# Nine root-mean-square norms: column and row sums in one TensorE visit, inverse root by Ln and Exp on ScalarE

### What is the reference?

```python
def rmsnorm(x, g):                       # x: (tokens, 1024)
    y = x * rsqrt(mean(x * x, axis=-1) + 1e-6)
    return y * g

# first block, two layers:  x = x + rmsnorm(mixer(rmsnorm(x) @ w_in) @ w_out)
# second block, layer 0:    h = h + even_mixer(rmsnorm(h));  h = h + conv_ffn(rmsnorm(h))
# second block, layer 1:    h = h + odd_mixer(rmsnorm(h));   h = h + conv_ffn(rmsnorm(h))
# output:                   rmsnorm(h)
```

### What does the change do?

`pe_sums` now multiplies the squares by a whole matrix of ones, which gives every partition the sums of all tokens; where the norm is also needed by rows, it makes the column sums in the same visit. ScalarE turns both into the inverse root by Ln and Exp, and `dve_diagonal`, `pe_spread` and `act_spread` are gone. The second panel's high part is made behind two squares instead of eight. The sums are placed later: in the middle of the third tile, or behind it; in the odd stage behind tile 3 instead of tile 1, with five PSUM banks in rotation for its first ten tiles instead of two. The next user of the sums' PSUM bank waits for the Ln alone.

```diff
 class Rstd:
-    def act_root / dve_inverse / dve_diagonal / pe_spread / act_spread
+    def pe_sums(self, pe, sums, columns=None):
+        c, parts = self.c, [(self.total, True, not self.last_on_pe)]
+        if self.last_on_pe:
+            parts.append((self.squares[(KD - 1) % 2], False, True))
+        for n, (square, start, stop) in enumerate(parts):
+            if n == 0:
+                pe.wait_ge(c.sum_added.sem, c.sum_added.at(self.adds))
+            else:
+                pe.wait_ge(c.squared.sem, c.squared.at(KD))
+            if self.spread is not None:
+                for u in range(0, self.tokens, 512):
+                    v = min(u + 512, self.tokens)
+                    done = pe.matmul(sums[:, u:v], c.ones[:], square[:, u:v], ...)
+            if self.columns:
+                for t, u in enumerate(self.starts):
+                    done = pe.matmul(columns[:, t:t + 1], square[:, u:u + P], c.ones[:, 0:1], ...)
+        done.then_inc(c.sums_ready.sem, 1)
+
+    def act_inverse(self, act, sums, columns=None):
+        c, n = self.c, self.tiles
+        wanted = [(self.spread[:], sums[:, 0:self.tokens])] if self.spread is not None else []
+        if self.columns:
+            wanted.append((self.rstd[:, 0:n], columns[:, 0:n]))
+        act.wait_ge(c.sums_ready.sem, c.sums_ready.at(1))
+        for out, square in wanted:
+            done = act.activation(out, square, ACT.Ln, scale=1.0 / D, bias=c.eps[:])
+        done.then_inc(c.root_made.sem, 1)
+        act.wait_ge(c.root_made.sem, c.root_made.at(1))
+        for out, _ in wanted:
+            done = act.activation(out, out, ACT.Exp, scale=-0.5)
+        done.then_inc(c.rstd_ready.sem, 1)
 
 ScalarE, in led_product_stage, ffn_layer and odd_stage:
                 for k in range(KD):
                     norm.act_square(act, k)
-                panels.hi(act, first + 1)
-                norm.act_root(act, sums)
-                norm.act_spread(act, sums)
+                    if k == 1:
+                        panels.hi(act, first + 1)
+                norm.act_inverse(act, sums, ...)
 
 TensorE, ffn_layer (led_product_stage with its own banks: slot 6 of tile 2; else ahead of tile 3):
                             if t == 3:
-                                pe.wait_ge(c.rstd_ready.sem, c.rstd_ready.at(1))
+                                pe.wait_ge(c.root_made.sem, c.root_made.at(1))
-                            if t == 1:
-                                norm.pe_sums(pe, sums)
-                            if t == 2:
-                                norm.pe_spread(pe, sums)
+                            (lambda slot: norm.pe_sums(pe, sums) if slot == FFN_SUMS_SLOT else None) if t == 2 else None
 
 TensorE, odd_stage:
-                    before = tile.n - (2 if tile.n < PER_GROUP else 1)
+                    before = tile.n - (5 if tile.n < LEAD + 2 else 2 if tile.n < PER_GROUP else 1)
 ...
+                    if h == 0:
+                        pe.wait_ge(c.root_made.sem, c.root_made.at(1))
+                    if h == 1:
+                        wait_taken(tiles[7])
+                        wait_taken(tiles[9])
 ...
                 for n in range(LEAD):
-                    if n == 2:
-                        norm.pe_sums(pe, sums)
-                        norm.pe_spread(pe, sums)
+                    if n == 4:
+                        norm.pe_sums(pe, sums, sums[:, 1528:1536])
                     run(tiles[n])
```

More of the change, by code:

```diff
@@ L174, in open_core @@
     c.act_squared = count("act_squared")
-    c.normed = count("normed")
     c.norm_hi = count("norm_hi")
@@ L201, in open_core @@
     c.root_made = count("root_made")
-    c.spread_ready = count("spread_ready")
     c.rstd_ready = count("rstd_ready")
@@ L405, in wide_tile, with row_tile @@
     return done
-def row_tile(pe, out, at, u, v, w_hi, w_lo, act_hi, act_lo, chunks, before_chunk=None):
+def row_tile(pe, out, at, u, v, w_hi, w_lo, act_hi, act_lo, chunks, before_chunk=None, between=None):
     for k in range(chunks):
@@ L413, in row_tile @@
         for x, (w, a) in enumerate(((w_hi, act_hi), (w_hi, act_lo), (w_lo, act_hi))):
+            if between is not None:
+                between(3 * k + x)
             done = pe.matmul(out[:, 0, 0:v - u], a[:, k, at:at + P], w[:, k, u:v], start=(k == 0 and x == 0),
@@ L516, in close @@
         pass
-SPREAD_SLOT = 15
+SUMS_SLOT_OWN = 6
 def led_product_stage(c, product, src, tokens, gain, split, update=None, side=None, opened=False):
@@ L550, in led_product_stage @@
         psum = [banks[:, width * r:width * (r + 1), :] for r in range(ring)]
-        sums = banks[:, 8 - (own or width):8, :].rearrange("p b n -> p (b n)")
+        free = banks[:, 8 - own:8, :].rearrange("p b n -> p (b n)") if own else None
+        sums, columns = (free[:, 0:tokens], free[:, 1016:1024]) if own else (banks[:, 5, :], banks[:, 7, 504:512])
         if side is not None:
-            side.first, side.banks = first, sums
+            side.first, side.banks = first, free
         def take_tiles(who, eng, took, g):
@@ L584, in _ @@
                     norm.act_square(act, k)
-                panels.hi(act, first + 1)
-                norm.act_root(act, sums)
-                if wide:
-                    norm.act_spread(act, sums)
-                else:
-                    act.wait_ge(c.rstd_ready.sem, c.rstd_ready.at(1))
+                    if k == 1:
+                        panels.hi(act, first + 1)
+                norm.act_inverse(act, sums, columns)
+                act.wait_ge(c.rstd_ready.sem, c.rstd_ready.at(1))
                 for g in range(first, first + n_panels):
@@ L616, in _ @@
                 panels.lo(dve, first + 1)
[L617 to L621, removed]
+                dve.wait_ge(c.rstd_ready.sem, c.rstd_ready.at(1))
                 for g in range(first, first + n_panels):
@@ L654, in _ @@
                             wait_taken(pe, at - ring)
-                        if at == ring - 1 and not own:
-                            pe.wait_ge(c.rstd_ready.sem, c.rstd_ready.at(1))
+                        if at == (ring if wide else ring - 1) and not own:
+                            pe.wait_ge(c.root_made.sem, c.root_made.at(1))
                         before = (lambda k: parts.wait(pe, k)) if at == 0 else None
                         between = side.between(pe, at) if side is not None else None
-                        if own and at == 2:
-                            between = lambda slot: norm.pe_spread(pe, sums) if slot == SPREAD_SLOT else None
+                        if wide and at == (2 if own else 3):
+                            between = lambda slot: norm.pe_sums(pe, sums, columns) if slot == (SUMS_SLOT_OWN if own else 0) else None
                         if tile[0] == "T":
@@ L663, in _ @@
                         else:
-                            done = row_tile(pe, out, tile[1] * P, tile[2], tile[3], w_hi, w_lo, parts.hi, parts.lo, product.chunks, before)
+                            done = row_tile(pe, out, tile[1] * P, tile[2], tile[3], w_hi, w_lo, parts.hi, parts.lo, product.chunks, before, between)
                         done.then_inc(c.product_ready.sem, 1)
-                        if at == (1 if wide else 5):
-                            norm.pe_sums(pe, sums)
-                        if at == 2 and wide and not own:
-                            norm.pe_spread(pe, sums)
+                        if at == 5 and not wide:
+                            norm.pe_sums(pe, sums, columns)
         norm.close()
@@ L672, in led_product_stage @@
     c.pool_step.base += 3 if padded else 0
-    c.dve_step.base += 1 if wide else 0
     c.act_took.base += sum(by_act(n) for n in range(len(kinds)))
@@ L724, in out_normed_stage @@
         sums = c.ps("mix_sums", [P, 512], stage)
-        norm = Rstd(c, stage, lambda k: halves(psum[k % RING], SEQ), SEQ, last_on_pe=True, shape=two)
+        norm = Rstd(c, stage, lambda k: halves(psum[k % RING], SEQ), SEQ, columns=False, spread=spread, last_on_pe=True, shape=two)
         with nc.Block() as block:
@@ L740, in _ @@
                     norm.act_square(act, k)
-                norm.act_root(act, sums)
-                norm.act_spread(act, sums, to=spread)
+                norm.act_inverse(act, sums)
             @block.vector
@@ L747, in _ @@
                     panels.lo(dve, g + 1)
-                norm.dve_diagonal(dve, Chain(dve, c.dve_step))
             @block.gpsimd
@@ L764, in _ @@
                 norm.pe_sums(pe, sums)
-                norm.pe_spread(pe, sums)
         norm.close()
-    c.dve_step.base += 1
 def load_stage(c):
@@ L3112, in odd_stage @@
         weight = [c.sb(f"stick{j}", [P, Stick.WIDE], into=stage) for j in range(2)]
-        norm = Rstd(c, stage, lambda k: c.hT[:, k, :], TOK, squares=[soft[:, 0:TOK], soft[:, TOK:2 * TOK]], total=weight[0][:, 0:TOK],
-                    diagonal=weight[1][:, 0:NB2 * P].rearrange("p (t n) -> p t n", t=NB2))
```

(45 more changed lines are left out.)

### What does the profiler show before the change?

How to read it: one execution, slowest core, us unless ns; L and a number is a source line. 1 busy time by engine, 2 the same in 40 slices (tenths; PEclk the granted TensorE clock), 3 DMA queues, 4 the chain that set the end, 5 groups by cost and what they waited for, 6 DMA issues and landing times. The chain is left out here.

```text
span 2549.7 us, 40082 instructions
## 1 busy us (share of the span) xinstructions
PE 2321.2 (91%) x17108; PEld 2169.5 (85%) x17108; DVE 1090.9 (43%) x1622; ACT 981.3 (38%) x1429; POOL 633.7 (25%) x499
## 2 busy tenths in 40 slices
PE   7997887987888997897898999997899999999999
PEld 6995587985587996796698999997888879999999
DVE  2438624438523214596524434433333433443443
ACT  4236533236533224424514323323545533332332
POOL 1012222112222604435303312312212211330331
PEclk9998997998988998998899999998899989999999
DMA  5332022220022210222023323332111102324322
GB/s 174 115 100 77 1 67 76 84 67 5 1 67 72 82 54 27 64 75 76 26 83 83 89 85 100 83 89 70 35 50 34 34 16 68 100 79 112 84 79 79
DMA packets 235201, 175.94 MB, mean 69 GB/s; under 512 B 7700, under 2 KB 230028, under 8 KB 234512
## 3 DMA queue, kind: packets, MB, share of 16 engines
q1 hardware_dynamic: 235024, 173.37, 22.6%
HBM read 171.20 MB, written 10.09 MB: 71 GB/s over the span
## 5 line engine op out<-in xcount | busy, mean ns | idle before, releaser
L328 DVE TENSOR_TENSOR panel_lo<-panel_raw,panel_hi 128x2048 fp32r<-128x2048 f32 (+2 forms) x150 | 328.5, 2190 | 475.7 <-ACT panel_hi L320 475.7
L320 ACT ACTIVATE panel_hi<-panel_raw 128x2048 fp32r<-128x2048 f32 (+2 forms) x155 | 276.1, 1781 | 448.0 <-PE product L403 305.1
L414 PE MATMUL product_banks<-panel_hi,scaled_hi 128*128 128x256 f32 x1008 | 288.3, 286 | 15.6 <-DVE scaled_lo L3586 12.6
L403 PE MATMUL product<-scaled_hi,panel_hi 128*128 128x264 f32 (+2 forms) x1408 | 287.2, 285 | 12.6 <-DVE panel_lo L328 5.6
L403 PE MATMUL product<-scaled_lo,panel_hi 128*128 128x264 f32 (+2 forms) x1408 | 286.9, 285 | 0.0
L403 PE MATMUL product<-scaled_hi,panel_lo 128*128 128x264 f32 (+2 forms) x1408 | 286.5, 285 | 0.0
L414 PE MATMUL product_banks<-panel_hi,scaled_lo 128*128 128x256 f32 x1008 | 285.8, 284 | 0.0
L414 PE MATMUL product_banks<-panel_lo,scaled_hi 128*128 128x256 f32 x1008 | 285.8, 284 | 0.0
L403 PEld LDWEIGHTS product<-scaled_hi,panel_hi 128*128 128x128 f32 x1408 | 219.9, 190 | 13.7 <-issue 7.5
L403 PEld LDWEIGHTS product<-scaled_lo,panel_hi 128*128 128x128 f32 x1408 | 219.9, 191 | 0.0
L403 PEld LDWEIGHTS product<-scaled_hi,panel_lo 128*128 128x128 f32 x1408 | 219.9, 190 | 0.0
(11 more groups left out here) (444 smaller groups left out, 5308.4 us busy)
## 6 DMA issues: line engine op xcount, KB each, us to landing
panel_raw<-in_w_in_dram SPq DMA_DIRECT2D x26, 1024.0 KB, 5.3
panel_raw<-in_ffn_w_gate_dram SPq DMA_DIRECT2D x44, 512.0 KB, 4.0
panel_raw<-in_ffn_w_up_dram SPq DMA_DIRECT2D x44, 512.0 KB, 5.3
panel_raw<-in_ffn_w_down_dram SPq DMA_DIRECT2D x32, 704.0 KB, 4.6
panel_raw<-in_even_w_in_dram SPq DMA_DIRECT2D x21, 1024.0 KB, 5.3
panel_raw<-in_odd_w_in_dram SPq DMA_DIRECT2D x12, 1024.0 KB, 5.2
panel_raw<-in_w_out_dram SPq DMA_DIRECT2D x8, 1024.0 KB, 5.1
panel_raw<-in_even_w_out_dram SPq DMA_DIRECT2D x8, 768.0 KB, 4.9
```

The costliest lines, as they stand in the source:

```text
L320: act.activation(c.hi[g % 2][:, 0:used], c.raw[g % 2][:, 0:used], ACT.Copy).then_inc(c.hi_made.sem, 1)
L328: dve.tensor_tensor(c.lo[g % 2][:, 0:used], c.raw[g % 2][:, 0:used], c.hi[g % 2][:, 0:used].bitcast(F32), ALU.subtract).then_inc(c.lo_made ...
L403: done = pe.matmul(to, weight(w, k), a[:, k, u:v], start=(k == 0 and x == 0), stop=(k == chunks - 1 and x == 2))
L414: done = pe.matmul(out[:, 0, 0:v - u], a[:, k, at:at + P], w[:, k, u:v], start=(k == 0 and x == 0), stop=(k == chunks - 1 and x == 2))
```

### What were the times without the change?

| what | value |
| --- | --- |
| time, median of 3 (lowest, highest) | 2547.46 us (2546.17, 2551.87) |
| the profiled execution: time, span | 2551.45 us, 2549.7 us |
| TensorE busy | 2321.2 us (91%) |
| VectorE, ScalarE, GpSimd busy | 1090.9, 981.3, 633.7 us |
| mean granted TensorE clock | 0.942 of full speed |
| TensorE busy around the norm of an FFN, 1353.00 to 1366.60 us | 9.97 of 13.60 us, clock 0.87 |
| the same, odd layer, 1749.00 to 1763.60 us | 5.06 of 14.60 us, clock 0.65 |
| the same, first layer, 40.00 to 52.10 us | 8.75 of 12.10 us, clock 0.86 |

### Faster or slower?

Change in run time: -1.5%.

| | before | after |
| --- | --- | --- |
| time, median | 2548.31 us (2546.17 to 2551.87, 4 runs) | 2508.64 us (2506.91 to 2511.46, 4 runs) |
| ratio to before, 95% interval | | 0.9848 (0.9837 to 0.9860) |
| span of the profiled execution | 2549.7 us | 2505.1 us |
| mean granted TensorE clock | 0.942 | 0.951 |

What follows compares the result with a forecast made beforehand. The prediction took TensorE to bound the kernel, idle around the norms. Savings of 13 (FFNs), 11 (odd stage), 5.6 (output projections) and 13 (other wide projections) made 43 us, less 5, giving 2509 us, range 2499 to 2524.

Steps and rivals of the forecast that it cites:

- TensorE bounds the kernel, and time saved at the norms moves the end: Whole kernel: TensorE is the limit and idles around the norms, so time saved there moves the end almost in full.
- Each FFN saves 6.5 us: Both FFNs: third tile starts at once, sums in its middle, about 1 us for one sum stays; 6.5 us saved, twice.
- Each output projection saves 2.8 us, all of it on the path: Ends of two output projections: one sum, Ln, Exp and hand-overs take 2.7 us; 2.8 us saved, twice.
- The other three wide projections save 13 us together: Two first-block input projections and the even one's second half: the FFN's gaps, shorter tile; 4 to 5 us each, 13 together.
- The odd stage saves 11 us, as tiles 2 and 3 fill the wait for GpSimd and the sums take 2.3 us: Odd stage: tiles 2 and 3 fill TensorE's wait, sums take 2.3 us; about 11 us saved if takes keep up.
- let VectorE and GpSimd start 3 us earlier than before: Odd stage: VectorE and GpSimd start only 3 us earlier than before, a reason given for new waits.
- The early high part makes the second panel ready in time: FFNs: the second panel is ready early, so the third tile starts at once; part of the 6.5 us each.
- 5 us were taken off for table loads and new waits in the odd stage: Allowance of 5 us against the sum, for new ScalarE table loads and new waits in the odd stage.
- The retention projection gives 0: Retention projection: it had no such wait for a norm, so 0 us saved.
- the sum of 43 us less 5: Whole kernel: terms 13 + 11 + 5.6 + 13 = 43 us saved, with 5 us taken off.

### Why was the prediction right, and where its terms missed?

The forecast was 2509 us, between 2499 and 2524; measured were 2508.64 us. The main cause of the gain is that TensorE stands idle less around the norms, and runs less at the lower clock there: the eight places where it waited for a norm are 38.2 us shorter in the traces. Two parts of the change bring this about. With the new sums, Ln and Exp in the old order the kernel gained 20.1 us, half of the 39.7. The rest came with the new order on top: with the second panel's high part made late again the gain was 21.2 us, and with the odd stage's old order put back 23.0 us. Each of these three gains has an interval of about 16 to 28 us, so "half" is rough. The parts can't be added up, because they lean on each other, and the new order without the new chain was not run.

- **TensorE bounds the kernel, and time saved at the norms moves the end.** Right. By how much earlier the same VectorE instructions start after the change than before, 38.2 us were won at the norms in the traces, against 39.7 us in the medians.
- **Each FFN saves 6.5 us.** Right: the traces show 6.9 and 6.6 us. The third tile starts at once, the sums in its middle wait 0.22 us, and the two later waits and the spread are gone. With the chain alone each FFN gained 4.3 us.
- **Each output projection saves 2.8 us, all of it on the path.** Right: 3.0 and 2.6 us in the traces, and with this part alone in the kernel before the time fell by 6.0 us.
- **The other three wide projections save 13 us together.** Somewhat high: 3.8, 5.2 and 2.4 us, 11.4 in all.
- **The odd stage saves 11 us, as tiles 2 and 3 fill the wait for GpSimd and the sums take 2.3 us.** This term was mis-sized; 7.7 us were measured. A wait for GpSimd of 3.30 us stayed, the granted clock was 0.50 behind it, and the sums took 4.3 us. The reason is the early high part, whose price the prediction left out. With that part made late again, and everything else of the change kept, the wait was 1.23 us, the clock stayed at 1.00, the sums took 2.2 us as forecast, and the stage gained 13.3 us (one trace). The new order itself is worth 11 to 14 us there, and the new chain costs about 1. The prediction also let VectorE and GpSimd start 3 us earlier than before: counted from the end of the FFN ahead of the stage, TensorE's sums, which wait for GpSimd, start after 20.1 us instead of 18.2, and VectorE takes the first product out of PSUM after 27.5 us instead of 25.1, so both are later.
- **The early high part makes the second panel ready in time.** Right, but the sum put no price on it, and it has one. Made early in the kernel before, with nothing else changed, it cost 8.9 us: VectorE's low part then runs into GpSimd's additions, one of which takes up to 2.98 us instead of 1.30 in an FFN and 3.09 us in the odd stage. In the changed kernel the sums come later, so that most of that delay meets a TensorE that has other work; in the odd stage it does not. The Trainium skill, "SBUF — State Buffer", section "SBUF: two separate sides", says that a VectorE instruction with two SBUF inputs and a GpSimd instruction that reads SBUF exclude each other, and that the one that starts first holds the other off for its whole length. The trace agrees: in the first FFN of the kernel before with the early high part, the low part ran from 1341.10 to 1343.47 us, and the addition, recorded from 1341.67 us on, ended at 1344.65, 1.18 us behind it; in 14 such meetings in two kernels it is always 1.14 to 1.19 us.
- **5 us were taken off for table loads and new waits in the odd stage.** The amount fitted and half the reason was wrong. Three of the nine norms load a second table between Ln and Exp, 1.28 us each, but with one common table loaded ahead the kernel took 2508.31 us, the same. The wait in the odd stage was real. The Trainium skill, "ScalarE: Activation LUTs", section "Table sets: the hidden batching unit", has Ln and then Exp at one load from a common table. That holds in this case only where the table was loaded by name or left by the stage ahead; elsewhere the compiled program loaded two.
- **The retention projection gives 0.** It lost about 3.7 us, and the last heads of the odd stage won 4.5; neither was forecast, and they nearly cancel. The last section has both.

So the sum of 43 us less 5 came out nearly exact with terms that were high by 3.3 us (odd) and 1.6 us (the three projections), and with an allowance whose main named reason cost nothing. That these errors match the allowance to a microsecond is luck; the mechanism was right at the FFNs and the output projections, and incomplete in the odd stage.

### What carries over to other kernels?

When the engine that bounds a kernel waits for a reduction, first place work that needs no result of it between its last input and its use, and shorten the chain as well: here the shorter chain gave about half by itself, and the order on top of it the rest. Before an elementwise pass of VectorE is pulled forward, look at what GpSimd does at that moment, as its chain may be the one that is waited for. A step of a reordering can lose by itself (+8.9 us here) and still be needed by the whole (18.5 us of the gain went without it), so parts of a schedule are to be judged with their partners. They are also to be judged stage by stage: the same early high part that brought about 24 us in five stages cost 5 to 6 us in the odd one, by one trace of each kernel. A kernel that makes it late in that stage alone was not run; an estimate from those two traces is that it would save another 5 us.

### What was not expected of the hardware?

**TensorE's pace at the same clock.** In the retention projection TensorE is busy all the time at full clock in both kernels, and yet slower after the change. The windows give us, PE busy (x), PEld, DVE, ACT, POOL, clock, DMA share, GB/s; before, then after:

```profile
805.00:830.00 25.00, 25.00 (x215) 25.00 (x214) 5.80 (x3) 8.79 (x14) 0.00 (x0) 1.00 0.28 86
```

```profile
789.00:814.00 25.00, 25.00 (x210) 25.00 (x210) 5.30 (x3) 8.50 (x14) 0.00 (x0) 1.00 0.28 85
```

210 matmuls instead of 215 in 25 us is 2.8 ns more for each, and over the projection's 1440 matmuls 4.0 us, near the 3.7 lost. The kernel with the new output projections alone and the one with the early high part alone have the 215 of before; the other four kernels with the new norms in all stages have 210 or 211. The new norms allocate fewer tiles, so that other tiles lie elsewhere in memory; whether that is the cause was not tried and stays open.

**How long the lower clock lasts after the same wait.** In the last heads of the odd stage TensorE waits 2.6 us for GpSimd in both kernels. The ten microseconds behind it, before and then after:

```profile
2073.00:2083.00 10.00, 10.00 (x42) 9.35 (x41) 3.41 (x4) 4.97 (x7) 2.02 (x1) 0.50 0.01 2
```

```profile
2036.50:2046.50 10.00, 10.00 (x53) 8.58 (x53) 3.46 (x5) 5.16 (x7) 2.02 (x1) 0.75 0.00 0
```

The granted clock was at its lower level (1.2 GHz) for all of this stretch before, and for half of it after. Of the 44.6 us between the two spans 4.5 were won here, in code that the change does not touch. It is not the change that does it: the profiled execution with the early high part alone, which has the old norms, also had 0.74 here and won 4.5 us, and those with the new chain in the old order and with the odd stage's order put back, which have the new norms, had 0.50. The single profiled executions therefore differ by more than the medians (39.7 us), and a shift of a few microseconds between two traces is not to be read as an effect before the clock of both stretches has been compared.
